# Hybrid decoder step: all four pages of a cache chunk asked for by SyncE's queue

## Chip, cores and metric

One core of a Trainium2 chip runs the whole step. The metric is the device time of one execution, in microseconds (us); before the change three runs gave 1616.37, 1621.77 and 1623.61 us, median 1621.77 us.

## The reference, cut to what matters

One layer of a decoder: 256 prompt tokens and 8 sample sequences of 4 new tokens each, D = 1024. An adaptive norm and one input projection feed two attention branches of 8 heads by 64: a stick-breaking one (no softmax) and a block-sparse softmax one (MoBA). The sample tokens also attend to 1024 past rows per sequence, which lie in paged caches: 8 pages of 128 rows per sequence, four caches (keys and values of either branch), and a page table says which page is which. After that come gates, an output projection, and a mixture of 32 experts, top 4.

```python
def gather_pages(cache, layer, page_table):
    rows = cache[layer, page_table]
    db, n_p, ps, h, d = rows.shape
    return rows.reshape(db, n_p * ps, h, d)

# per sample sequence, stick-breaking branch
z = q @ [k_past, k_new]; a = stick_breaking_weights(z)
o = a[..., :past] @ v_past + a[..., past:] @ v_new
```

## The kernel before, in words

All weights of the attention half and all cache pages come through one ring of four slots of 1 MB (`ring`, SLOTS = 4). A list `stream` (L383 to L450) gives the order: 36 weight chunks, then 64 page chunks, each of which holds four pages (HALF = 4) of 128 rows by 512 numbers, 256 KB a page; then the last weights. The page chunks come in eight stages of eight: keys and values of four groups, in the order of L438: K1, K2, V1, K3, V2, K4, V3, V4 (K1 is the key stage of group 0, V1 the value stage of group 0, and so on). In V4 a weight chunk of the gates stands behind each pair of page chunks (L441, L442).

SyncE (SP) walks the stream (L508 to L524). For a page chunk it first reads page numbers out of the table in SBUF into registers (`value_load`, L513), then waits until the chunk that held the slot has been used (`used`, L516), then issues the page DMAs (L524). Before the change it does so for pages 0 and 1 of each chunk; GpSimd (POOL) does the same for pages 2 and 3 (`load_pages`, L602 to L613), with its own reads (L608), its own wait and its own DMAs (L613). Two sets of semaphores count arrivals: `landed` for SP's half, `paged` for POOL's. TensorE (PE) waits for both in `await_chunk` (L477).

In a key stage (`scores`, L1776) PE transposes each chunk's four pages (`turn_keys`, L1753, matmuls of line L1761), ScalarE and VectorE copy them out, and PE multiplies with the queries (`row_scores`, L1766). In a value stage (`values`, L1807) PE takes two chunks together, so that two slots come free at once. Matmuls proper all have the line L1583, that of a helper. Between stages there are stretches in which PE waits for the weights of attention from ScalarE and VectorE.

On POOL, four calls of `load_pages` stand between its other work: padding queries (`pad_queries`, L626) and writing new rows to the outputs (`rows_out_of`, L622; issued on lines L623 and L624). The two outputs mb_v and sb_k stand behind the pages of K1. Expert weights follow after the ring is done (L526 to L542), into a buffer that lies over the ring, on SP's queue.

```python
pages = [sp.value_load(ptab[0:1, at + j:at + j + 1], ...) for j in range(HALF // 2)]   # L513
if n >= SLOTS:
    sp.wait_ge(used, n - SLOTS + 1)                                                    # L516
for j, page in enumerate(pages):                                                       # L522
    src = cache[0, bass.ds(page, 1)].rearrange("a p h d -> (a p) (h d)")
    sp.dma_start(slot4(n)[:, j, :], src).then_inc(landed[n % SLOTS], 16)               # L524
```

Of the kernel before, what the change touches and what calls it, by code (L numbers as in the profile page):

```python
# [39 lines left out]
HALF = PAGES // 2  # L40
# [25 lines left out]
SLOTS = 4  # L66
# [12 lines left out]
def gu_used(it, j):  # L79

    if not isinstance(it, int) or it == 0:
        return it * EXP_CHUNKS + (j + 1)
    return it * EXP_CHUNKS - DN_CHUNKS + j + 1
# [58 lines left out]
def build(nc, t, o):  # L142
    ctx = ExitStack()
    with ctx:
        def sb(name, shape, dt=F32):
            return ctx.enter_context(nc.sbuf_tensor(name, shape, dt))

        def sem(name):
            return ctx.enter_context(nc.semaphore(name))
# [20 lines left out]
        ptab = sb("ptab", [1, NSEQ * PAGES], I32)  # L170
# [16 lines left out]
        def c3(ap, b):  # L187
            return ap.rearrange("p (a b) -> p a b", b=b)
# [136 lines left out]

        in_const, in_c, in_gain, in_x, in_misc, in_pt = sem("in_const"), sem("in_c"), sem("in_gain"), sem("in_x"), sem("in_misc"), sem("in_pt")
        landed = [sem(f"landed{s}") for s in range(SLOTS)]
        paged = [sem(f"paged{s}") for s in range(SLOTS)]
        used = sem("used")
        mix_high, mix_low, halves_used = sem("mix_high"), sem("mix_low"), sem("halves_used")  # L330
        hp_high, hp_low, op_high, op_low = sem("hp_high"), sem("hp_low"), sem("op_high"), sem("op_low")
# [51 lines left out]
        stream, mod_chunk = [], {}  # L383
# [21 lines left out]
        for at, c in enumerate(PROJ):  # L405
            for kh in range(2):
# [3 lines left out]
                n = AHEAD + BETWEEN * (2 * at + kh)  # L410
# [6 lines left out]
        page_chunk, GATE_END, BRANCH_END = {}, [], []  # L417
# [31 lines left out]
        for c in range(2):  # L449
            add_cols(w_out, 512 * c)  # L450
        NSTREAM = len(stream)
        lands, total, paged_total = [], [0] * SLOTS, [0] * SLOTS
        for n, item in enumerate(stream):
            total[n % SLOTS] += 16 * (HALF // 2 if item[0] == "pages" else 1)
            paged_total[n % SLOTS] += 16 * (HALF // 2 if item[0] == "pages" else 0)
            lands.append((total[n % SLOTS], paged_total[n % SLOTS] if item[0] == "pages" else 0))


        MIX = [n for n, item in enumerate(stream) if item[0] == "w4"]
# [11 lines left out]
        def slot(n):  # L471
            return ring[:, n % SLOTS, :]

        def slot4(n):
            return c3(ring[:, n % SLOTS, :], 512)

        def await_chunk(eng, n):  # L477
            eng.wait_ge(landed[n % SLOTS], lands[n][0])
            if lands[n][1]:
                eng.wait_ge(paged[n % SLOTS], lands[n][1])  # L480


        OUT_END = [BRANCH_END[-1] + 2 * (c + 1) for c in range(2)]
# [22 lines left out]
        @block.sync  # L506
        def _(sp):
            for n, item in enumerate(stream):  # L508
                if item[0] == "pages":
                    _, cache, at = item  # L510
                    if stream[n - 1][0] != "pages":
                        sp.wait_ge(in_pt, 16)
                    pages = [sp.value_load(ptab[0:1, at + j:at + j + 1], min_val=0, max_val=cache.shape[1] - 1)  # L513
                             for j in range(HALF // 2)]
                if n >= SLOTS:
                    sp.wait_ge(used, n - SLOTS + 1)  # L516
                if item[0] == "w":
                    sp.dma_start(slot(n), item[1]).then_inc(landed[n % SLOTS], 16)
                elif item[0] == "w4":
                    sp.dma_start(slot4(n), item[1]).then_inc(landed[n % SLOTS], 16)  # L520
                else:
# [4 lines that stand above are left out]
            def load_gate_up(it, e):  # L526
                for j in range(GU_CHUNKS):
                    if not isinstance(it, int) or it:
                        sp.wait_ge(chunks_used, gu_used(it - 1, j))
                    else:  # L530
                        sp.wait_ge(used, min(NSTREAM - SLOTS + j + 1, NSTREAM))
                    src = w_gu[bass.ds(e, 1), :, j, :].rearrange("a p n -> (a p) n")
                    sp.dma_start(wide[:, j, :], src).then_inc(expert_in[j], 16)  # L533

            def load_down(it, e):
                for j in range(DN_CHUNKS):
                    if not isinstance(it, int) or it:
                        sp.wait_ge(chunks_used, dn_used(it - 1, j))
                    else:
                        sp.wait_ge(used, NSTREAM)  # L540
                    src = w_dn[bass.ds(e, 1), :, j, :].rearrange("a p n -> (a p) n")
                    sp.dma_start(wide[:, GU_CHUNKS + j, :], src).then_inc(expert_in[GU_CHUNKS + j], 16)  # L542

            def load_bias(it, e):
                if not isinstance(it, int) or it:
                    sp.wait_ge(bb_ready, it)
                sp.dma_start(bgrow[0:1, :], t["b_gu"][0, bass.ds(e, 1), :]).then_inc(brow_in, 16)

            load_bias(0, 0)
            load_gate_up(0, 0)  # L550
            load_down(0, 0)
            sp.wait_ge(ids_ready, 1)
            before = 0
            for it in range(1, NE + 1):
                if it < NE:
                    e = sp.value_load(eid[0:1, RANKS[it]:RANKS[it] + 1], min_val=0, max_val=NE - 1)
                    load_bias(it, e)
                    load_gate_up(it, e)
                if it > 1:
                    load_down(it - 1, before)  # L560
                before = e
            most = sp.value_load(cnt_i[0:1, 0:1], min_val=0, max_val=NTOK + CAP - CAP // 4)
            with sp.Fori(1, NT) as tp:
                with sp.If(most > tp * CAP):
                    with sp.Fori(0, NE) as r:
                        e = sp.value_load(eid[0:1, bass.ds(r, 1)], min_val=0, max_val=NE - 1)
                        it = tp * LATE + r
                        load_bias(it, e)
                        load_gate_up(it, e)
                        load_down(it, e)  # L570
                sp.nop()
            sp.nop()

            sp.wait_ge(back_in, 1)
            for i, (a, n) in enumerate(TILES):
                sp.wait_ge(chunks_used, gu_used(NE - 1, 2 * i + 1))
                sp.dma_start(wide[0:n, 2 * i:2 * i + 2, :].rearrange("p s c -> p (s c)"),
                             Y4[TOPK * a:TOPK * (a + n), :].rearrange("(p k) n -> p (k n)", k=TOPK)).then_inc(back[i], 16)
            for i, (a, n) in enumerate(TILES):
                sp.wait_ge(y_ready, i + 1)  # L580
                dst = o["y_prompt"][0, a:a + n, :] if i < 2 else o["y_sample"].rearrange("b t n -> (b t) n")
                sp.dma_start(dst, base[0:n, i, :]).then_inc(y_out, 16)
            sp.wait_ge(y_out, 16 * NT)
# [3 lines left out]
        def _(pool):  # L587
# [11 lines left out]
            pool.dma_start(wr[:, :, :], t["w_router"][0].rearrange("(k p) e -> p k e", p=P)).then_inc(in_misc, 16)  # L599
            pool.memset(QP, 0.0).then_inc(qp_zero, 1)  # L600

            def load_pages(a, b):  # L602

                for n in range(a, b):
                    if stream[n][0] != "pages":
                        continue
                    _, cache, at = stream[n]
                    pages = [pool.value_load(ptab[0:1, at + j:at + j + 1], min_val=0, max_val=cache.shape[1] - 1)  # L608
                             for j in range(HALF // 2, HALF)]
                    pool.wait_ge(used, n - SLOTS + 1)  # L610
                    for j, page in enumerate(pages):
                        src = cache[0, bass.ds(page, 1)].rearrange("a p h d -> (a p) (h d)")
                        pool.dma_start(slot4(n)[:, HALF // 2 + j, :], src).then_inc(paged[n % SLOTS], 16)  # L613

            def mix_lows(a, b):
                for h in range(a, b):
                    pool.wait_ge(mix_high, h + 1)
# [23 lines left out]
            pool.wait_ge(proj_free, PROJ.index(V_SB) + 1)  # L641
            rows_out_of(o["sb_v_prompt"], o["sb_v_sample"], vn[0], out_rows)

            pool.wait_ge(in_pt, 16)
            first = page_chunk["k", 0, 0]
            load_pages(first, first + SLOTS - 1)
            pool.wait_ge(qp_zero, 1)
            pool.wait_ge(tr_free, 9)
            pad_queries(0)
            load_pages(first + SLOTS - 1, first + 8)  # L650
            rows_out_of(o["mb_v_prompt"], o["mb_v_sample"], vn[1], out_rows)
            rows_out_of(o["sb_k_prompt"], o["sb_k_sample"], natks, out_rows)
            load_pages(first + 8, page_chunk["k", 2, 0])
            pool.wait_ge(s_fill, 2)
            pool.wait_ge(qp_ready, 1)
            pad_queries(1)
            load_pages(page_chunk["k", 2, 0], page_chunk["v", 3, 7] + 1)
            pool.wait_ge(mix_low, 32)
            mix_lows(32, 2 * len(MIX))
            pool.wait_ge(x1_ready, 2)  # L660
# [1449 lines left out]
```

## Time and profile before

| what | value |
| --- | --- |
| runs | 1616.37, 1621.77, 1623.61 us |
| profiled execution | 1619.32 us, span in the profile 1617.6 us |
| PE busy | 1380.0 us (85% of the span) |
| mean granted TensorE clock | 0.913 of full speed |
| page stages | from about 179 to about 443 us of the span |
| SP's and POOL's page DMAs | 128 each, 256 KB each |

A span is counted from the first to the last instruction; the execution is longer by what lies around it. "Busy" is time with an instruction in the engine. On a queue (SPq, POOLq) a duration is what the issuing sequencer took, not the transfer; the transfer's end is the landing. The granted clock is the share of TensorE's full speed (2.4 GHz) that the chip gave; 0.5 is 1.2 GHz.

### The profile page before, as it was taken

Reading aid. Unit: us, or ns where it says so; the run is one execution under the profiler, and the core shown is the slowest. Engines: PE = TensorE matmul, PEld = TensorE weight load, DVE = VectorE, ACT = ScalarE, POOL = GpSimd, SP = SyncE. Lnnn points to the kernel's source line nnn. Section 1 sums busy time; section 2 is a strip of 40 time slices with the busy share of each in tenths; the row PEclk is TensorE's granted clock in tenths of the full one; section 3 lists DMA queues with packets and bytes.
Section 4 is the critical chain, followed back from the end, with each engine's and each line's share of the span. In section 5 each row is a group of like instructions: output and inputs, shape, how many; then the busy total and the mean of one; then the engine's idle time right before and its main releaser. Section 6 shows DMA issues by size and latency. Waiting matters only on the chain.

```text
span 1617.6 us, 21742 instructions
## 1 busy us (share of the span) xinstructions
PE 1380.0 (85%) x8299; PEld 723.4 (45%) x8299; DVE 398.6 (25%) x759; ACT 282.7 (17%) x496; POOL 293.9 (18%) x288
## 2 busy tenths in 40 slices
PE   4799977788899578999999898899999889986667
PEld 2457753353699444444434443343444334332222
DVE  2358235553122532121111102111111211110103
ACT  1213444343233200111000101100010110000000
POOL 1336523222276010101001110100111010010000
PEclk9899989898999778998999899999989999977777
DMA  9665778776744637999999999999999999999974
GB/s 331 263 259 174 263 276 291 257 288 216 278 157 149 274 131 270 420 420 421 421 421 420 421 420 420 420 415 419 413 420 418 411 420 394 422 419 419 420 294 166
DMA packets 110253, 547.08 MB, mean 338 GB/s; under 512 B 14576, under 2 KB 14696, under 8 KB 57603
## 3 DMA queue, kind: packets, MB, share of 16 engines
q1 hardware_dynamic: 92704, 496.93, 77.0%
q0 software_dynamic: 16544, 45.72, 7.7%
q10 hardware_dynamic: 898, 3.01, 0.5%
q8 instruction: 67, 1.10, 0.3%
q14 instruction: 40, 0.32, 0.1%
HBM read 540.35 MB, written 13.63 MB: 342 GB/s over the span
## 4 chain that ended last, share of the span: by engine, by line
PE 54%; DMA 34%; DVE 5%; ACT 3%; SPq 2%; issue 1%; POOL 1%; ACTq 0%; POOLq 0%; DVEq 0%
PE PS L1583 48%; DMA wide<-in_w_down 19%; DMA wide<-in_w_gu 10%; PE PS L1761 4%; DMA ring<-in_w_in 3%; SPq L533 1%; DMA arena<-in_g_norm 1%; DMA ring<-in_cache_sb_v 1%; POOL WL L619 1%; PE PS L1937 1%; SPq L542 1%; ACT WL L770 0%; PE PS L1956 0%; PE PS L1737 0%; DMA ring<-in_w_ada 0%
## 5 line engine op out<-in xcount | busy, mean ns | idle before, releaser
L1583 PE MATMUL PS<-wide,arena 128*32 128x256 f32 (+2 forms) x4416 | 786.2, 512 | 101.8 <-DMA wide<-in_w_down 52.2
L1583 PEld LDWEIGHTS PS<-wide,arena 128*32 128x32 f32 (+2 forms) x4416 | 314.2, 141 | 546.2 <-issue 384.6
L687 POOL DMA_INDIRECT choice_rows<-arena,rows_of x31 | 31.8, 1026 | 693.7 <-ACT arena L1037 447.5
L619 POOL TENSOR_TENSOR WL<-ring,WL 128x1024 fp32r<-128x1024 f32 x48 | 119.6, 2506 | 132.9 <-ACT WL L770 132.8
L1583 PE MATMUL PS<-WH,WL 128*128 128x288 f32 x768 | 106.0, 299 | 6.3 <-DVEq L1340 3.1
L1583 PEld LDWEIGHTS PS<-WH,WL 128*128 128x128 f32 x768 | 104.2, 190 | 10.2 <-DVEq L1340 3.4
L1494 DVE TENSOR_SCALAR arena<-PS 128x256 f32<-128x256 f32 (+1 forms) x23 | 12.2, 529 | 346.6 <-PE PS L1583 346.6
L1583 PE MATMUL PS<-WL,WH 128*128 128x512 f32 (+1 forms) x288 | 74.4, 421 | 12.2 <-POOL WL L619 6.7
L770 ACT ACTIVATE WL<-ring 128x1024 fp32r<-128x1024 f32 x56 | 58.1, 1055 | 149.7 <-DMA ring<-in_w_in 92.7
L1045 ACT ACTIVATE arena<-arena 128x256 f32<-128x256 f32 (+1 forms) x23 | 11.5, 500 | 367.8 <-DVEq L1495 367.8
L1583 PE MATMUL PS<-ring,arena 128*32 128x512 f32 x256 | 61.4, 656 | 16.8 <-DMA ring<-in_cache_sb_v 13.7
L1761 PE MATMUL PS<-cst,ring 128*128 128x128 f32 x512 | 64.9, 283 | 12.5 <-ACT arena L863 6.5
L1761 PEld LDWEIGHTS PS<-cst,ring 128*128 128x128 f32 x512 | 58.1, 145 | 31.1 <-issue 25.9
L1583 PEld LDWEIGHTS PS<-WL,WH 128*128 128x128 f32 (+1 forms) x288 | 50.1, 176 | 39.3 <-DVE WH L1154 7.2
L1472 DVE TENSOR_TENSOR arena<-PS,arena 128x512 f32<-128x512 f32 x9 | 6.2, 692 | 245.8 <-PE PS L1583 245.8
L1019 ACT ACTIVATE arena<-arena 128x512 f32<-128x512 f32 x18 | 11.3, 630 | 280.8 <-DVEq L1474 268.3
L1457 DVE COPY small<-PS 128x1 f32<-128x1 f32 x32 | 5.1, 159 | 185.8 <-PE PS L1583 184.0
L1583 PE MATMUL PS<-arena 128*32 128x32 f32 (+5 forms) x392 | 42.1, 413 | 9.7 <-ACT arena L889 6.1
L668 POOL PARTITION_BROADCAST arena<-arena x9 | 20.7, 2296 | 160.4 <-issue 160.4
L678 POOL DMA_INDIRECT arena<-token_rows,rows_of x32 | 33.9, 1059 | 65.6 <-DVE rows_of L1464 38.2
L1583 PEld LDWEIGHTS PS<-ring,arena 128*32 128x32 f32 x256 | 14.9, 120 | 57.0 <-issue 57.0
L1956 PE MATMUL PS<-cst,arena 128*128 128x128 f32 x136 | 27.7, 324 | 12.2 <-DVE arena L1488 12.2
(280 smaller groups left out, 1120.5 us busy)
## 6 DMA issues: line engine op xcount, KB each, us to landing
wide<-in_w_gu SPq DMA_DIRECT2D x256, 1024.0 KB, 23.5
wide<-in_w_down SPq DMA_DIRECT2D x128, 1024.0 KB, 25.0
ring<-in_w_ada SPq DMA_DIRECT2D x24, 1024.0 KB, 7.1
ring<-in_w_in SPq DMA_DIRECT2D x20, 1024.0 KB, 7.9
ring<-in_cache_sb_k SPq DMA_DIRECT2D x32, 256.0 KB, 4.3
ring<-in_cache_sb_k POOLq DMA_DIRECT2D x32, 256.0 KB, 5.4
ring<-in_cache_sb_v SPq DMA_DIRECT2D x32, 256.0 KB, 4.3
ring<-in_cache_sb_v POOLq DMA_DIRECT2D x32, 256.0 KB, 4.8
```

The costliest lines, as they stand in the source:

```text
L533: sp.dma_start(wide[:, j, :], src).then_inc(expert_in[j], 16)
L542: sp.dma_start(wide[:, GU_CHUNKS + j, :], src).then_inc(expert_in[GU_CHUNKS + j], 16)
L619: pool.tensor_tensor(low, raw_half(h), high.bitcast(F32), ALU.subtract).then_inc(mix_low, 1)
L668: pool.partition_broadcast(bb, bgrow[0:1, :], P).then_inc(bb_ready, 1)
L678: pool.indirect_dma_start(XR[it % 2 if isinstance(it, int) else 0][:, 0:D // n], None, H2.rearrange("t (h n) -> (t h) n", h=n), bass.Indir ...
L687: pool.indirect_dma_start(Y4.rearrange("t (h n) -> (t h) n", h=n), bass.IndirectOffsetOnAxis(ap=rows_of[:, at, 0:1], axis=0), YB[it % 2 if ...
L770: act.activation(mix_part(h)[0], raw_half(h), ACT.Copy).then_inc(mix_high, 1)
L1494: chain(TS(g, PS[:, 0, 0:w], LIMIT, None, ALU.min))
L1583: return T.matmul(out, lhsT, rhs, start=start, stop=stop, skip_group_check=True)
L1761: last = T.transpose(PS[:, key_bank(tp), p * P:(p + 1) * P], slot4(chunk)[:, pg, p * P:(p + 1) * P], ident)
L1937: last = T.transpose(PS[:, 6 + k // 4, (k % 4) * P:(k % 4 + 1) * P], rows[:, k * P:(k + 1) * P], ident)
L1956: last = T.transpose(PS[:, 2 + h, k * P:(k + 1) * P], cols[:, at % 2::2], ident)
```

## The change

SP reads all four page numbers of a chunk and issues all four page DMAs, all counted by `landed`. POOL's `load_pages`, its four calls, its wait for the page table and the semaphores `paged` are gone.

```diff
@@ sync
                     pages = [sp.value_load(ptab[0:1, at + j:at + j + 1], min_val=0, max_val=cache.shape[1] - 1)
-                             for j in range(HALF // 2)]
+                             for j in range(HALF)]
@@ build
-        lands, total, paged_total = [], [0] * SLOTS, [0] * SLOTS
+        lands, total = [], [0] * SLOTS
         for n, item in enumerate(stream):
-            total[n % SLOTS] += 16 * (HALF // 2 if item[0] == "pages" else 1)
-            paged_total[n % SLOTS] += 16 * (HALF // 2 if item[0] == "pages" else 0)
-            lands.append((total[n % SLOTS], paged_total[n % SLOTS] if item[0] == "pages" else 0))
+            total[n % SLOTS] += 16 * (HALF if item[0] == "pages" else 1)
+            lands.append(total[n % SLOTS])
@@ await_chunk
-            eng.wait_ge(landed[n % SLOTS], lands[n][0])
-            if lands[n][1]:
-                eng.wait_ge(paged[n % SLOTS], lands[n][1])
+            eng.wait_ge(landed[n % SLOTS], lands[n])
@@ gpsimd
-            def load_pages(a, b):
...
-            pool.wait_ge(in_pt, 16)
-            first = page_chunk["k", 0, 0]
-            load_pages(first, first + SLOTS - 1)
             pool.wait_ge(qp_zero, 1)
             pool.wait_ge(tr_free, 9)
             pad_queries(0)
-            load_pages(first + SLOTS - 1, first + 8)
             rows_out_of(o["mb_v_prompt"], o["mb_v_sample"], vn[1], out_rows)
             rows_out_of(o["sb_k_prompt"], o["sb_k_sample"], natks, out_rows)
-            load_pages(first + 8, page_chunk["k", 2, 0])
             pool.wait_ge(s_fill, 2)
             pool.wait_ge(qp_ready, 1)
             pad_queries(1)
-            load_pages(page_chunk["k", 2, 0], page_chunk["v", 3, 7] + 1)
```

## Rows read from the trace of the kernel before

**Rows 1.** The page: its head, and the shares of the chain that ended last.

```profile
span 1617.6 us, 21742 instructions
...
PE 54%; DMA 34%; DVE 5%; ACT 3%; SPq 2%; issue 1%; POOL 1%; ACTq 0%; POOLq 0%; DVEq 0%
```

**Rows 2.** Windows by stage (V1, K3, K4, V3, V4), columns as in the first line.

```profile
core 0: us, PE busy (x) PEld busy (x) DVE busy (x) ACT busy (x) POOL busy (x), PEclk, DMA share, GB/s
...
237.20:268.80 31.60, 22.25 (x122) 8.47 (x120) 15.66 (x21) 15.13 (x22) 9.70 (x23) 0.89 0.69 240
268.80:293.90 25.10, 23.50 (x231) 16.26 (x229) 11.07 (x16) 11.00 (x26) 9.60 (x18) 1.00 1.00 360
...
326.80:351.90 25.10, 23.50 (x231) 16.26 (x229) 11.07 (x16) 11.00 (x26) 9.87 (x18) 1.00 0.99 366
351.90:385.60 33.70, 28.15 (x155) 12.23 (x151) 18.94 (x42) 14.40 (x47) 6.58 (x12) 0.90 0.60 209
385.60:443.40 57.80, 48.94 (x285) 33.47 (x286) 10.71 (x9) 17.88 (x30) 10.16 (x14) 0.91 0.68 241
```

**Rows 3.** PE's timeline in K3 and K4: start us, us, instruction.

```profile
277.36 1.97 PE L1761 MATMUL PS<-cst,ring 128*128 128x128 f32 x16
...
280.26 1.97 PE L1761 MATMUL PS<-cst,ring 128*128 128x128 f32 x16
...
346.98 1.97 PE L1761 MATMUL PS<-cst,ring 128*128 128x128 f32 x16
```

**Rows 4.** Waits of PE on the ring: us in total, times, longest us.

```profile
PE PS L1583 <- DMA ring<-in_cache_sb_v: 13.7, 2, 6.9
...
PE PS L1583 <- DMA ring<-in_cache_mb_v: 3.1, 2, 2.0
```

**Rows 5.** Waits of SP's queue on the page line: us in total, times, longest us.

```profile
SPq L524 <- PE PS L1583: 110.0, 35, 12.6
...
SPq L524 <- PE PS L1761: 23.0, 7, 5.8
```

**Rows 6.** Line L513, SP's page numbers: count, ns min/median/max, first and last start.

```profile
L513 SPq TENSOR_LOAD <-ptab x128: 264/268/1337, 145.7 to 421.3; - x128
L513 SPq FUSED_REGOPS  x128: 147/152/181, 146.2 to 421.6; - x128
```

**Rows 7.** Line L524, SP's page DMAs of one cache, same columns.

```profile
L524 SPq DMA_DIRECT2D ring<-in_cache_sb_k x32: 332/333/1307, 152.2 to 224.3; - x32
```

**Rows 8.** SP's timeline at V1's last four chunks: start us, us, instructions.

```profile
246.34 7.36 SPq L524 DMA_DIRECT2D ring<-in_cache_sb_v  x8
```

**Rows 9.** Line L524 from 209 to 210.5 us: one chunk's two DMAs.

```profile
L524 SPq DMA_DIRECT2D ring<-in_cache_sb_k x2: 332/332/332, 209.4 to 209.9; - x2
...
DMA to landing us min/median/max: 2.7/2.8/2.9
```

**Rows 10.** SP's timeline at the fifth chunk of K1: start us, us, instructions.

```profile
181.57 0.85 SPq L524 DMA_DIRECT2D ring<-in_cache_sb_k  x2
```

**Rows 11.** DMA issues: out<-in, queue, count, KB each, median us to landing.

```profile
ring<-in_cache_sb_k SPq DMA_DIRECT2D x32, 256.0 KB, 4.3
ring<-in_cache_sb_k POOLq DMA_DIRECT2D x32, 256.0 KB, 5.4
...
ring<-in_w_out SPq DMA_DIRECT2D x4, 1024.0 KB, 5.0
```

**Rows 12.** Line L623, outputs on POOL.

```profile
L623 POOL DMA_DIRECT2D out_mb_v_prompt<-arena x1: 732/732/732, 191.5 to 191.5; - x1
L623 POOL DMA_DIRECT2D out_sb_k_prompt<-arena x1: 752/752/752, 192.7 to 192.7; - x1
```

**Rows 13.** Line L524 from 192.6 to 201 us.

```profile
L524 SPq DMA_DIRECT2D ring<-in_cache_sb_k x6: 332/333/1307, 192.7 to 200.0; - x6
```

**Rows 14.** Line L513 from 193.5 to 199 us.

```profile
L513 SPq TENSOR_LOAD <-ptab x4: 269/720/887, 194.5 to 198.8; - x4
```

**Rows 15.** Line L520 in V4, the gates' weights.

```profile
L520 SPq DMA_DIRECT2D ring<-in_w_in x4: 389/432/433, 385.6 to 426.3; - x4
...
DMA to landing us min/median/max: 6.7/7.6/8.1
```

More of the change, by code:

```diff
@@ L327, in build @@
         landed = [sem(f"landed{s}") for s in range(SLOTS)]
-        paged = [sem(f"paged{s}") for s in range(SLOTS)]
         used = sem("used")
@@ L600, in _ @@
             pool.memset(QP, 0.0).then_inc(qp_zero, 1)
-            def load_pages(a, b):
[L604 to L613, printed above, removed]
             def mix_lows(a, b):
```

## The prediction

> **What bounds the kernel now.** I start with the page: the profiled execution has a span of 1617.6 us, and the chain that ended last is PE for 54% and DMA for 34% [rows 1]. The change touches only the page stages, so the chain as a whole says little; I go on to the windows by stage. In a key stage PE is busy 23.5 of 25.1 us at full clock [rows 2]: PE bounds it. The timeline shows the rhythm: transposes of one chunk begin at 277.36, those of the next at 280.26, so PE takes **2.9 us a chunk** [rows 3]. In V1 it is busy for 22 of 32 us only [rows 2]; its waits on pages add up to 13.7 + 3.1 us, in four waits [rows 4]. So today the pages come in time in the key stages, and cost 16.8 us in the value stages. Last I read SP's queue: on the page line it waited 110.0 + 23.0 = 133 us for slots, in 42 waits [rows 5]. That is all the room it has.
>
> **The change part by part.**
>
> *SP's turn.* For each page SP does a table read of 0.268 us, a register operation of 0.152 [rows 6], a few short ones, and the DMA issue of 0.333 [rows 7]. What they make together is seen where SP runs without waiting: at 246.34, for V1's last four chunks, it issues eight DMAs, two a chunk, in 7.36 us [rows 8]. Within a chunk two issues are some 0.52 apart (209.4 to 209.9 [rows 9]) and the last takes 0.33, so three turns fill 7.36 - 0.85 = 6.5 us: 2.17 us for two pages, 1.08 for one. Four pages make a turn of **4.33 us**. Over 64 chunks the change adds 64 x 2.17 = 139 us to SP, which has 133 us of waiting to put it in. PE wants a chunk every 2.9 us in the key stages. So I expect SP to become the bound from the point where it first falls behind.
>
> *Where it falls behind.* The first four chunks of K1 are issued early, while PE still projects. The fifth is issued when its slot comes free, at 181.57 [rows 10], and PE's work before it is unchanged. From there SP needs 4.33 a chunk, and the slots come free faster. Up to the eighth chunk of K4 there are 3 + 5 x 8 = 43 turns: 181.57 + 43 x 4.33 = 367.8 us. SP waits in between only where PE keeps a chunk for more than four turns less the landing, 17.3 - 4.7 = 12.6 us. Between stages PE is held up, but SP by then is four chunks or less ahead, so I count nothing there, and up to 2 us for the upper bound.
>
> *Landing.* Two pages asked for 0.52 apart on an otherwise idle queue landed 2.7 and 2.9 us after their issues [rows 9], so some 0.65 to 0.7 apart; four pages: 2.7 + 3 x 0.67 = 4.7 us after the first issue. A whole megabyte in one DMA took 5.0 [rows 11], which agrees. So the eighth chunk of K4 lands at 372.5. Today PE begins on it at 346.98 [rows 3]. That makes **+25.5 us** at this point.
>
> *The outputs on POOL.* POOL now reaches the outputs mb_v and sb_k right after padding the queries, some 10 us sooner than 191.5 and 192.7 [rows 12]. Today, behind their issue, one of SP's page issues took 1.307 instead of 0.333 us [rows 13] and four table reads took 2.6 us together (0.269 + 0.887 + twice the median 0.72) instead of 1.07 [rows 14]: 2.5 us lost on SP, which are hidden in its waiting. After the change the same falls into the stretch where SP is the bound, or shortly before. Bounds 0 and 2.5; I take **+2.5**, since the outputs' own issue moves inside that stretch.
>
> *V3 and V4.* In V3 the prompt's work stands between the pairs: 33.7 us for eight chunks [rows 2] against SP's 8 x 4.33 = 34.6, with four of them fetched ahead; so no more is lost. In V4 PE waits for pages 3.1 us today [rows 4], because a gate chunk's megabyte is asked for by SP in between POOL's pages: such chunks land 6.7 to 8.1 us after issue [rows 15], alone 5.0 [rows 11]. After the change the four pages go first and land 4.7 us after the slot is free, the gate chunk some 2.2 us later in asking and 2 to 3 us quicker in landing. I take **-2.5** for V4; bounds 0 and -5.
>
> *POOL.* It loses 128 issues and reads; none of its other work was late because of them on the path, so nothing. Padding the second queries moves earlier too, and is needed only in K3. After V4 all is counted from the last chunk's use (the experts' loads start behind it), so the shift stays to the end.
>
> *Sum.* 25.5 + 2.5 - 2.5 = +25.5 us on the profiled execution's 1619.3: 1644.8. The median of the runs shown, 1621.8, is 2.5 us above that execution, which would give 1647.3; I give 1646.
>
> **A rule against it.** The row shows that a page costs 1.08 us to ask for on SP [rows 8] and lands 0.65 to 0.7 us behind the one before [rows 9], so asking is the dearer part. The Trainium skill (DMA: Bandwidth & Descriptors, section Issuing engines are not separate DMA queues) says that all issuing engines share the same DMA engines, so that several issuers save only the time to initiate a DMA, usually small beside the DMA itself. By that rule POOL's half would buy next to nothing, and the first rival below would hold; here the row is on the other side of that "usually".
>
> **The rivals.**
>
> *A: the landing decides, not the asking (faster).* POOL's pages land later than SP's, 5.4 against 4.3 us [rows 11]. If the last-landing half is what PE waits for, and SP can ask for four pages within PE's 2.9 us, the waits of 13.7 + 3.1 us [rows 4] go: 1619.3 - 16.8 = 1602.5. The four issues alone would fit (4 x 0.52 = 2.1 us), so it decides on the table reads: they stand ahead of the wait for the slot, and are free as long as SP waits there. For it speak SP's 133 us of waiting [rows 5]; against it, that its waiting is used up by 139 us of new work, and that at 246.34 it already runs back to back [rows 8].
>
> *B: the ring covers the key stages (slower, little).* If SP only loses where slots come free four at a time, as at 246.34, that is three turns of 2.17 more in V1 and in V2: 13 us, less 2.5 in V4: 1629.8. It would need PE to take 4.33 us or more a chunk in K1 to K4; 2.9 [rows 3] speaks against it.
>
> *C: the clock falls as well (slower, more).* V1 and V3, where PE waits, show a granted clock of 0.89 and 0.90, K3 and K4 1.00 [rows 2]. With PE at work 2.9 of each 4.33 us, stretches at 1.2 GHz may come into the key stages too. At that level a chunk takes at most 5.8 us, 1.45 more than SP's turn. While SP is ahead in the ring this is made up again; if it holds for half of K2 to K4, 12 chunks, and is not made up, it adds 17: 1662.
>
> **How the numbers follow.** The forecast gets 0.78, A 0.06, B 0.07, C 0.09. The forecast's own range: without the outputs' term and with 5 us back in V4, 1619.3 + 20.5 = 1639.8; with 2 us of waiting for slots, a turn longer by 0.1 (4.3 over 43 turns), 3 us of PE's lag at low clock and the median's 2.5, about 1659. To hold eight in ten it reaches on to B and C: 1630 to 1664. What a measurement of this kernel can tell from no change is about 0.5%, 8 us. A is faster by more; B lies just outside the bound, and a little less than it would be within: faster 0.05, same 0.06, slower 0.89.
>
> **What would show it.** Right: the eight-issue stretch on SP becomes 16 issues with 4.33 us a chunk; SP's waiting on the page line falls from 133 us to some 20 to 30, most of it ahead of the fifth chunk and in V4; PE's waits on pages rise from 17 to about 50 us, and now appear on L1761 as well; K3 and K4 grow from 25.1 to some 33 us each, V3 stays near 33.7; the last transposes of K4 begin near 375. Wrong: a turn on SP well below 4.33 us (reads and issues overlap), PE's key stages still at 2.9 us a chunk, or SP still waiting over 60 us between the fifth chunk of K1 and the end of K4. If the time is above 1660 with K stages past 35 us, it is the clock (C), seen in PEclk of those windows.

## The result, and the profile after

| | before | after |
| --- | --- | --- |
| median of six runs each, side by side | 1622.04 us | 1660.59 us |
| lowest to highest | 1616.37 to 1623.61 | 1654.35 to 1662.06 |
| profiled execution (span) | 1619.32 (1617.6) | 1656.23 (1654.4) |
| mean granted clock | 0.913 | 0.906 |

The change costs **38.5 us**: ratio 1.0241, 95% interval 1.022 to 1.0261. Of the span's 36.8 us nearly all lies in the page stages, as the windows show. First the page of the kernel after: its head, the chain that ended last by engine and by line (beside [rows 1]), and the pages' line among the DMA issues (beside [rows 11]).

```profile
span 1654.4 us, 21723 instructions
...
PE 46%; DMA 30%; SPq 13%; DVE 4%; issue 4%; ACT 2%; POOL 1%; ACTq 0%; DVEq 0%
PE PS L1560 43%; DMA wide<-in_w_gu 14%; DMA wide<-in_w_down 12%; SPq L520 5%; SPq L509 5%; DMA ring<-in_w_in 3%; SPq L529 2%; DMA arena<-in_x_sample 1%; SPq L538 1%; PE PS L1914 1%; POOL WL L602 1%; ACT WL L747 0%; DVE arena L1158 0%; DVE arena L1159 0%; PE PS L1933 0%
...
ring<-in_cache_sb_k SPq DMA_DIRECT2D x64, 256.0 KB, 3.3
```

SP's queue was 2% of the chain and is 13% now, with two page lines of equal weight, 5% each: L520 issues the pages, L509 reads their numbers. (Lines have moved: L513 is L509 now, L524 is L520, the gates' L520 is L516, the helper L1583 is L1560, L1761 is L1738.) A page, meanwhile, lands sooner after its issue than before (3.3 us at the median against 4.3 and 5.4 [rows 11]). So it is not the way from issue to landing that got longer. That points to the asking, which the experiments test.

The windows by stage of the kernel after, in the order K1, K2, V1, K3, V2, K4, V3, V4 (beside [rows 2]):

```profile
core 0: us, PE busy (x) PEld busy (x) DVE busy (x) ACT busy (x) POOL busy (x), PEclk, DMA share, GB/s
176.20:203.30 27.10, 21.36 (x180) 15.05 (x184) 11.06 (x16) 10.73 (x17) 3.75 (x12) 1.00 0.72 236
203.30:241.70 38.40, 28.27 (x277) 19.39 (x265) 16.13 (x21) 14.66 (x22) 0.00 (x0) 0.87 0.69 224
241.70:281.40 39.70, 27.86 (x122) 10.48 (x119) 15.65 (x21) 15.13 (x22) 1.32 (x8) 0.83 0.76 239
281.40:312.20 30.80, 23.82 (x231) 16.30 (x229) 11.06 (x16) 10.99 (x26) 0.00 (x0) 1.00 0.73 236
312.20:350.10 37.90, 26.90 (x128) 10.30 (x128) 16.47 (x30) 12.98 (x22) 0.00 (x0) 0.86 0.78 247
350.10:382.20 32.10, 24.52 (x224) 16.83 (x222) 11.06 (x16) 10.29 (x25) 0.00 (x0) 0.95 0.74 234
382.20:420.60 38.40, 30.99 (x155) 12.40 (x150) 18.94 (x42) 14.39 (x47) 0.00 (x0) 0.82 0.72 235
420.60:479.10 58.50, 49.29 (x289) 33.91 (x288) 10.71 (x9) 17.87 (x30) 3.91 (x2) 0.91 0.70 238
```

| stage | K1 | K2 | V1 | K3 | V2 | K4 | V3 | V4 | sum |
| --- | --- | --- | --- | --- | --- | --- | --- | --- | --- |
| before, us | 24.4 | 33.7 | 31.6 | 25.1 | 32.9 | 25.1 | 33.7 | 57.8 | 264.3 |
| after, us | 27.1 | 38.4 | 39.7 | 30.8 | 37.9 | 32.1 | 38.4 | 58.5 | 302.9 |

The stages give 38.6 us. K1 begins 2.9 us sooner than before (176.2 against 179.1), and what follows the pages takes 1.1 us more: 38.6 - 2.9 + 1.1 = 36.8. The 2.9 can't be credited to the change: over the kernels of this study the first transposes of K1 begin anywhere from 173.95 to 179.09 us, and e4 and e6b, which leave POOL its part, have 174.71 and 173.95. What to see in a row: K3's DMA share fell from 1.00 to 0.73 and its rate from 360 to 236 GB/s, while PE is busy for about as long as before (23.82 us against 23.50). Neither PE nor the DMA engines fill the stage any more.

What SP does is in its waits on the page line (beside [rows 5]), which fell from 133 to 25 us. They all lie ahead of K1's fifth chunk or in V4; between these SP waits for no slot.

```profile
SPq L520 <- PE PS L1560: 21.1, 7, 8.0
...
SPq L520 <- PE PS L1738: 4.0, 1, 4.0
```

And PE's waits on the ring (beside [rows 4]) rose from 17 to 42 us, and stand in the key stages too (L1738), where there were next to none:

```profile
PE PS L1560 <- DMA ring<-in_cache_sb_v: 17.9, 6, 4.0
PE PS L1738 <- DMA ring<-in_cache_mb_k: 13.0, 9, 3.3
PE PS L1738 <- DMA ring<-in_cache_sb_k: 7.8, 6, 2.8
...
PE PS L1560 <- DMA ring<-in_cache_mb_v: 3.5, 2, 3.3
```

SP's timeline (start us, us, instructions; beside [rows 8, 10]) shows the turn, the time from one chunk's first issue to the next chunk's: V1's last four chunks take 15.10 us, where two pages of each took 7.36.

```profile
178.73 0.33 SPq L520 DMA_DIRECT2D ring<-in_cache_sb_k  x1
...
253.48 15.10 SPq L520 DMA_DIRECT2D ring<-in_cache_sb_v  x16
...
372.34 0.33 SPq L520 DMA_DIRECT2D ring<-in_cache_mb_k  x1
...
376.62 42.39 SPq L520 DMA_DIRECT2D ring<-in_cache_mb_v  x40
```

Within a chunk the four issues take 3 x 0.52 + 0.33 = 1.9 us, so three turns fill 15.10 - 1.9 = 13.2: **4.40 us** a turn. That is a mean: by the starts of the issues in the trace two of these turns are 4.28 us and one is 4.64. The first row is the fifth chunk of K1, the third the eighth of K4. Of the 43 turns between them 29 take 4.28 to 4.35 us, 4.30 in the mean, and 14 take 4.53 to 6.26. The last row is the eight chunks of V3 and the first two of V4.

PE's timeline in K3 and K4 (beside [rows 3]) has lost its rhythm of 2.9: where a page was waited for (in brackets), a chunk now begins some 3.5 to 4.6 us behind the one before, at 362.15 even 6.2.

```profile
294.32 1.97 PE L1738 MATMUL PS<-cst,ring 128*128 128x128 f32 x16 [1.34 <-DMA ring<-in_cache_mb_k]
298.03 1.97 PE L1738 MATMUL PS<-cst,ring 128*128 128x128 f32 x16 [0.75 <-DMA ring<-in_cache_mb_k]
302.60 1.97 PE L1738 MATMUL PS<-cst,ring 128*128 128x128 f32 x16 [1.61 <-DMA ring<-in_cache_mb_k]
...
362.15 3.38 PE L1738 MATMUL PS<-cst,ring 128*128 128x128 f32 x16 [3.29 <-DMA ring<-in_cache_mb_k]
...
377.28 1.97 PE L1738 MATMUL PS<-cst,ring 128*128 128x128 f32 x16 [0.56 <-DMA ring<-in_cache_mb_k]
...
414.40 6.24 PE L1560 MATMUL PS<-ring,arena 128*32 128x512 f32 x16 [3.31 <-DMA ring<-in_cache_mb_v]
```

### The profile page after: what moved, and what is told of

Read it like the earlier page. It is cut to its first block, busy times and chain, and to the rows that moved or that the text cites. A ratio compares the mean times of both kernels' runs of the same rounds, so it can differ in the third digit from the quotient of the medians.

```text
span 1654.4 us, 21723 instructions
## 1 busy us (share of the span) xinstructions
PE 1395.3 (84%) x8299; PEld 727.3 (44%) x8299; DVE 396.4 (24%) x759; ACT 282.8 (17%) x496; POOL 222.6 (13%) x160
## 4 chain that ended last, share of the span: by engine, by line
PE 46%; DMA 30%; SPq 13%; DVE 4%; issue 4%; ACT 2%; POOL 1%; ACTq 0%; DVEq 0%
PE PS L1560 43%; DMA wide<-in_w_gu 14%; DMA wide<-in_w_down 12%; SPq L520 5%; SPq L509 5%; DMA ring<-in_w_in 3%; SPq L529 2%; DMA arena<-in_x_sample 1%; SPq L538 1%; PE PS L1914 1%; POOL WL L602 1%; ACT WL L747 0%; DVE arena L1158 0%; DVE arena L1159 0%; PE PS L1933 0%
## 5 line engine op out<-in xcount | busy, mean ns | idle before, releaser
L1560 PE MATMUL PS<-wide,arena 128*32 128x256 f32 (+2 forms) x4416 | 790.6, 515 | 99.0 <-DMA wide<-in_w_gu 56.3
L1560 PEld LDWEIGHTS PS<-wide,arena 128*32 128x32 f32 (+2 forms) x4416 | 315.5, 141 | 545.3 <-issue 378.9
L1560 PE MATMUL PS<-WH,WL 128*128 128x288 f32 x768 | 108.4, 303 | 9.7 <-ACT arena L905 4.0
L1560 PEld LDWEIGHTS PS<-WH,WL 128*128 128x128 f32 x768 | 106.6, 195 | 13.7 <-ACT arena L905 4.9
L1738 PE MATMUL PS<-cst,ring 128*128 128x128 f32 x512 | 66.6, 287 | 30.9 <-DMA ring<-in_cache_mb_k 13.0
L1560 PE MATMUL PS<-ring,arena 128*32 128x512 f32 x256 | 72.9, 722 | 21.5 <-DMA ring<-in_cache_sb_v 17.9
L1738 PEld LDWEIGHTS PS<-cst,ring 128*128 128x128 f32 x512 | 59.6, 148 | 50.4 <-DMA ring<-in_cache_mb_k 18.6
L1560 PE MATMUL PS<-WL,WH 128*128 128x512 f32 (+1 forms) x288 | 70.0, 402 | 12.8 <-DVE WH L1131 6.4
L1560 PEld LDWEIGHTS PS<-WL,WH 128*128 128x128 f32 (+1 forms) x288 | 47.1, 166 | 37.7 <-DVE WH L1131 7.3
L1560 PE MATMUL PS<-arena 128*32 128x32 f32 (+5 forms) x392 | 41.2, 406 | 9.8 <-ACT arena L866 6.1
L1560 PEld LDWEIGHTS PS<-ring,arena 128*32 128x32 f32 x256 | 17.8, 129 | 70.5 <-issue 70.5
L1231 DVE COPY arena<-PS 128x512 f32<-128x512 f32 x32 | 22.0, 691 | 64.6 <-PE PS L1738 64.5
```

The lines of the kernel that those rows point to most:

```text
L1231: V.tensor_copy(KT(tp // HALF % 8)[:, :, (tp % HALF) * P:(tp % HALF + 1) * P], c3(PS[:, key_bank(tp), :], P)).then_inc(kt_dve, 1)
L1560: return T.matmul(out, lhsT, rhs, start=start, stop=stop, skip_group_check=True)
L1738: last = T.transpose(PS[:, key_bank(tp), p * P:(p + 1) * P], slot4(chunk)[:, pg, p * P:(p + 1) * P], ident)
```

## The experiments

The theory: SP's turn, that is what it does for four pages between two waits, is the bound from the fifth chunk on. It falls if the turn can be shortened without moving anything back to POOL and the time stays; or if two kernels with the same turn and different owners of the transfers differ as before and after do. The rivals: four pages on one queue land later than two and two (rival L of the expectations); the clock; the outputs that moved (rival O). Each time is compared with the kernel before, run beside it on the same chip (1619.94, 1618.6 and 1618.83 us in the three batches).

**e1, one read for four numbers** (kernel after; the range checks stay).

```diff
-                    pages = [sp.value_load(ptab[0:1, at + j:at + j + 1], min_val=0, max_val=...) for j in range(HALF)]
+                    _, pages = nc.values_load_multi_w_load_instructions(
+                        ptab[0:1, at:at + HALF], engines=(mybir.EngineType.SP,), min_val=0, max_val=...)
```

> The changed kernel, but SP reads the four page numbers of a chunk with one table read instead of four; the range checks on each number stay. Theory 1 (SP's turn, reads plus issues, is the bound): the turn falls by three reads of 0.27 us plus gaps, from 4.29 to about 3.4 us a chunk; that is still over PE's 2.9, but near it, so K3 takes 26 to 28 us instead of 30.8 and the whole 1628 to 1642 us. Rival L (the landing of four pages on one queue is the bound, some 5.5 us after the first issue): the landing is untouched, so the time stays within 8 us of 1660 and K3 near 31.

Measured: 1631.89 us, ratio 1.0075 (1.0051 to 1.0099). SP's timeline at the same four chunks, then SP's waits:

```profile
243.53 12.20 SPq L520 DMA_DIRECT2D ring<-in_cache_sb_v  x16
```

```profile
SPq L520 <- PE PS L1560: 49.7, 14, 6.9
...
SPq L520 <- PE PS L1738: 7.6, 2, 4.8
```

The turn is (12.20 - 1.9) / 3 = 3.43 us, 0.87 less than most turns of the kernel after (4.30); three reads less of 0.268 us are 0.80 of that. SP waits 57 us again, and 26.5 of the 38.5 us are back (12.0 are left). The same four DMAs go through the same queue. One forecast missed: by PE's timeline K4 takes 28.0 us here but K3 still 30.9, with page waits of 3.5 us and a granted clock of 0.94 in it.

**e1b, one read and no range checks** (kernel after; the registers are taken as they are read).

```diff
+                        ptab[0:1, at:at + HALF], engines=(mybir.EngineType.SP,), ...,
+                        skip_runtime_bounds_check_because="...")
```

> As with one read for four numbers, and without the range checks on them. Theory 1: the turn falls to one read and four issues, about 2.4 us, below PE's 2.9; SP waits for slots again (over 80 us on the page line), PE's key stages are back at 25 us, and since all pages of a chunk are asked for within 2.1 us the time is that of the kernel before or better, 1605 to 1625 us. Rival L: still within 8 us of 1660.

Measured: 1621.15 us, ratio 1.001 (0.9988 to 1.0032): the whole loss is gone, with all 256 pages on SP. SP's timeline; SP's waits; PE's longest waits on the ring:

```profile
244.60 9.44 SPq L521 DMA_DIRECT2D ring<-in_cache_sb_v  x16
```

```profile
SPq L521 <- PE PS L1561: 94.3, 33, 12.1
...
SPq L521 <- PE PS L1739: 19.5, 6, 5.8
```

```profile
PE PS L1561 <- DMA ring<-in_cache_sb_v: 15.7, 2, 8.3
```

The turn is (9.44 - 1.9) / 3 = 2.5 us, under PE's 2.9, and SP waits 114 us again. Most turns are a little shorter, 2.39 by the starts of the issues, against 3.43 in e1: the four checks cost SP some 1.0 us a chunk. Nor is it the kind of queue: POOL's pages came by one that the page of the profile calls software_dynamic, and here all pages come by SP's hardware_dynamic one, as in the kernel after. But PE's two waits in V1 and V2 are no shorter than before the change (13.7, [rows 4]). That speaks against rival A's price, and e6b takes it up.

**e2, no reads at all** (kernel after; the look-up in the page table is left out, each chunk takes pages in the order of the cache, as many bytes).

```diff
-                    pages = [sp.value_load(ptab[0:1, at + j:at + j + 1], ...) for j in range(HALF)]
+                    pages = [at + j for j in range(HALF)]
```

> The changed kernel with page numbers fixed at build time: the look-up in the page table is left out, the same number of pages of the same size is loaded. Theory 1: a turn is four bare issues, about 1.5 us; time as with one read and no check or a few us less, 1600 to 1622. Rival L: 1650 or more, since all four pages still come by one queue.

Measured: 1621.27 us in one run; SP's timeline:

```profile
241.31 8.18 SPq L519 DMA_DIRECT2D ring<-in_cache_sb_v  x16
```

16 issues in 8.18 us; by their starts the three turns are 1.79, 1.90 and 2.25, 2.0 in the mean (about 1.5 was expected). Four issues alone keep up with PE, and the transfers of one queue do too. Shortening the turn from 2.5 to 2.0 gains nothing more. What carried the turn past PE's pace was reading and checking the numbers.

**e5, the two outputs later** (kernel after; POOL waits until K1's fourth chunk is used before them).

```diff
+            pool.wait_ge(used, page_chunk["k", 0, 4])
             rows_out_of(o["mb_v_prompt"], o["mb_v_sample"], vn[1], out_rows)
```

> The changed kernel, with POOL's outputs mb_v and sb_k held back until K1's fourth chunk is used, about where they stood before the change. Theory 1 with the outputs' term: the long turns of SP at K1's fifth and sixth chunk (6.26 and 5.30 us) move some 8 us later but stay, because SP is the bound there as well; the time stays within 4 us of the changed kernel. Rival O (the outputs issued earlier are what costs): at least 10 us come back, 1650 or less.

Measured: 1659.76 us, ratio 1.0241 (1.0196 to 1.0286): no gain. The slow reads were moved, not removed. SP's reads (count, ns min/median/max, first and last start) at the start of K1 in the kernel after, with its page issues, then the reads of e5 at the old place and at the new:

```profile
L509 SPq TENSOR_LOAD <-ptab x3: 264/754/1500, 180.9 to 183.7; - x3
...
L520 SPq DMA_DIRECT2D ring<-in_cache_sb_k x7: 332/333/1352, 178.7 to 186.0; - x7
```

```profile
L509 SPq TENSOR_LOAD <-ptab x4: 262/266/278, 181.1 to 182.8; - x4
...
L509 SPq TENSOR_LOAD <-ptab x5: 261/264/906, 187.0 to 194.1; - x5
...
L520 SPq DMA_DIRECT2D ring<-in_cache_sb_k x5: 333/607/1307, 187.8 to 194.8; - x5
```

SP's slow reads and issues stand behind POOL's issues of the outputs in both kernels (from 177.6 to 180.1 us after the change, from 186.6 to 189.1 in e5); why they are slow no run shows. As SP is the bound at both places, it costs about the same at both: turns of 6.26 and 5.30 us after the change, one of 7.01 in e5, against 4.30.

**e3, the reads alone** (kernel before; SP reads all four numbers and issues its two).

```diff
-                             for j in range(HALF // 2)]
+                             for j in range(HALF)]
...
-                    for j, page in enumerate(pages):
+                    for j, page in enumerate(pages[:HALF // 2]):
```

> The kernel before, but SP reads all four page numbers of a chunk and still issues only two DMAs; POOL does its half as before. The reads alone, with nothing moved in the DMA queues. Theory 1 (SP's turn): a turn of 4 x 0.55 + 2 x 0.52 = 3.25 us, a little under the 3.43 of the kernel with one read for four numbers, so 5 to 12 us slower than before, 1625 to 1634, with K3 and K4 near 28 us. Rival L (landing on one queue): no change from before.

Measured: 1625.41 us, ratio 1.0047 (1.0029 to 1.0065). SP's timeline, then its waits:

```profile
246.19 11.03 SPq L524 DMA_DIRECT2D ring<-in_cache_sb_v  x8
```

```profile
SPq L524 <- PE PS L1583: 55.0, 16, 9.9
...
SPq L524 <- PE PS L1761: 9.9, 3, 5.0
```

A turn of (11.03 - 0.85) / 3 = 3.39 us, with POOL still carrying its half: slower by 6.8 us, though no transfer has moved. The reads take 68 of SP's 133 us of waiting.

**e4, three pages on SP, one on POOL** (kernel before).

```diff
+SP_PAGES = 3
...
-                             for j in range(HALF // 2)]
+                             for j in range(SP_PAGES)]
...
-                             for j in range(HALF // 2, HALF)]
+                             for j in range(SP_PAGES, HALF)]
```

> The kernel before, with three pages of a chunk asked for by SP and one by POOL. Theory 1: SP's turn is 3 x 1.08 = 3.25 us as with the two extra reads, POOL's is 1.2, so the same 5 to 12 us slower than before, 1625 to 1634. Rival L: three of four pages on one queue cost some three quarters of the 38 us, 1640 to 1655.

Measured: 1632.06 us, ratio 1.0084 (1.006 to 1.0108). SP's timeline:

```profile
247.28 11.46 SPq L525 DMA_DIRECT2D ring<-in_cache_sb_v  x12
```

The turn is (11.46 - 1.37) / 3 = 3.36 us (three issues take 2 x 0.52 + 0.33 = 1.37), and SP's waits are 69 us, both near e3's; the time is 6.7 us more. e1, with 3.43, is at 1631.89. So at a turn of 3.4 the turn does not tell the time to better than some 7 us. Where e3 saves them wasn't found.

**e6b, two and two, with one read each and no checks** (kernel before; both queues). It gives rival A its best case: asking made as quick as it gets.

```diff
+                        ptab[0:1, at:at + HALF // 2], engines=(mybir.EngineType.SP,), ...,
+                        skip_runtime_bounds_check_because="...")
...
+                        ptab[0:1, at + HALF // 2:at + HALF], engines=(mybir.EngineType.Pool,), ...,
+                        skip_runtime_bounds_check_because="...")
```

> The kernel before, still split between SP and POOL, with one read for each queue's two page numbers and no range check. Theory 1: SP's turn falls from 2.17 to some 1.35 us, POOL's from 2.29 to some 1.5; both are far below PE's 2.9 already, so only the chunks of V1 and V2 that are asked for four at a time come sooner, by a microsecond or two each: 0 to 6 us faster than before, 1614 to 1622. If asking were what PE waits for in V1 and V2, its 14 us of waits there would fall to under 8.

Measured: 1618.4 us, ratio 1.0001 (0.9986 to 1.0017). SP's timeline; SP's waits; PE's wait:

```profile
241.13 5.86 SPq L525 DMA_DIRECT2D ring<-in_cache_sb_v  x8
```

```profile
SPq L525 <- PE PS L1585: 148.9, 41, 14.2
...
SPq L525 <- PE PS L1763: 28.6, 8, 6.5
```

```profile
PE PS L1585 <- DMA ring<-in_cache_sb_v: 15.1, 2, 8.1
```

SP's turn fell to 1.55 us (the mean of the three by the issues' starts; the last of the four chunks took 1.2 us instead of 0.85) and SP waits 177 us for slots. PE's two waits in V1 and V2 stay at 15 us; under 8 was named for the case that asking is what PE waits for there. Quicker asking did not take them; more slots, or slots given back sooner, might, and wasn't tried.

**e7, every number read twice** (kernel after): a longer turn still, to see whether the time goes on with it, and whether the clock adds its own.

```diff
-                             for j in range(HALF)]
+                             for j in list(range(HALF)) * 2][HALF:]
```

> The changed kernel, with every page number read twice by SP: four more table reads a chunk that nothing uses. Theory 1: the turn grows by 4 x 0.55 = 2.2 us to 6.5, and as SP waits for slots only 25 us in the changed kernel, nearly all of 61 x 2.2 = 134 us is paid; 105 to 130 us over the changed kernel after what V4's slack hides, 1765 to 1790 us; K3 and K4 near 50 us. Rival L (landing): no change, 1655 to 1665.

Measured: 1771.34 us, ratio 1.0932 (1.0828 to 1.1035). SP's timeline at three chunks of V1, SP's waits on the page line, and PE at half clock:

```profile
291.15 15.21 SPq L520 DMA_DIRECT2D ring<-in_cache_sb_v  x12
```

```profile
SPq L520 <- PE PS L1560: 2.3, 2, 1.8
```

```profile
349.52 3.67 PE L1738 MATMUL PS<-cst,ring 128*128 128x128 f32 x16 [4.00 <-DMA ring<-in_cache_mb_k]
```

The turn is (15.21 - 1.9) / 2 = 6.65 us, 2.25 more than after the change. From K1's fifth chunk to V3's last are 51 turns; by the issues' starts they take 339.8 us here and 229.8 after the change, 110.0 of the 110.7 us between the medians. Where the transposes take 3.67 instead of 1.97 us the granted clock is 0.50, that is 1.2 GHz, and PE still waits ahead of them. So the counting of turns needs next to nothing for the clock here.

The turns and the times side by side:

| kernel | who asks | SP's turn, us (mean of the turns shown) | most turns where SP does not wait, us | against before, us |
| --- | --- | --- | --- | --- |
| e6b | SP 2, POOL 2 | 1.55 | 1.53 | -0.2 |
| e2 | SP 4 | 2.0 | 1.80 | +1.3 |
| before | SP 2, POOL 2 | 2.17 | 2.17 | 0 |
| e1b | SP 4 | 2.5 | 2.39 | +1.2 |
| e4 | SP 3, POOL 1 | 3.36 | 3.23 | +13.5 |
| e3 | SP 2, POOL 2 (SP reads 4) | 3.39 | 3.26 | +6.8 |
| e1 | SP 4 | 3.43 | 3.43 | +12.0 |
| after | SP 4 | 4.40 | 4.30 | +38.5 |
| e7 | SP 4 | 6.65 | 6.50 | +152.5 |

Up to 2.5 us nothing is seen, from 3.4 on the time is longer: the knee lies between these, and so do PE's 2.9 us a chunk [rows 3]. No kernel beat the one before.

## Why the prediction was right, and where its sizes were off

**The bound: right.** SP's turn became what PE waits for, as the forecast said, and the signs it named are there: 16 issues where there were eight, SP's waits at 25 us (20 to 30 named), PE's waits at 42 (about 50) with L1738 among them, K3 and K4 at 30.8 and 32.1 (about 33), K4's last transposes at 377.28 (near 375). e1b and e2 undo the loss by the turn alone. The time, 1660.59, is 14.6 us above the 1646 given, in the range but near its end. The forecast's own part of the range is missed: it was to end at about 1659, a sum in which the median's 2.5 us stand twice (1647.3 has them already), so at 1656.6. What holds 1660.59 is the stretch added for the rivals. Three terms were too small.

**The turns: 4.9 us short.** From 178.73 to 372.34 the 43 turns took 193.6 us; 43 x 4.33 = 186.2 and the outputs' 2.5 were predicted, 188.7. The plain turn was right: 29 turns take 4.28 to 4.35 us. The outputs' term was about right: three reads took 1.50 + 0.75 + 0.26 us instead of 3 x 0.268, and an issue 1.35 instead of 0.33, 2.7 us in all. What the sum lacked are the other 12 turns, of 4.53 to 5.76 us: they are 5.5 us longer than 12 x 4.33. In four of them one page issue takes 0.56 to 1.798 us, the longest at 204.6, while POOL sends nothing; eight are some 0.3 us longer without a slow issue. The cause of either is open. The landing, 377.28 - 372.34 = 4.9 against 4.7, was right, with some luck: the two pages it was scaled from [rows 9] were not alone, POOL asked for its two at 209.85 and 210.44. Counted from the first of these issues, which came 2.8 us earlier than before the change, K4's end is late by 30.3 + 2.8 = 33.1 us (28.0 predicted).

**V3 at nothing: the step that failed, 4.7 us.** The prediction held SP's 8 x 4.33 = 34.6 us against a stage of 33.7 and took the first four chunks as "fetched ahead". But by its own numbers little of that lead was left: the first issue for V3 would come at 367.8 + 4.33 + 2.5 = 374.6, 5.3 us ahead of the stage, then at 351.9 + 28.0 = 379.9. The trace has it at 376.62, 5.6 us ahead of the stage (341.42 against 351.9 before: 10.5). From there ten chunks go out in 42.39 us, back to back, (42.39 - 1.9) / 9 = 4.5 a turn. The eighth is asked for from 408.52 on, the last of its pages lands at 414.3, and PE's last pair begins at 414.40 after a wait of 3.31. That is 32.2 us into the stage. Before it was 30.0 us into it, without a wait:

```profile
381.92 3.63 PE L1583 MATMUL PS<-ring,arena 128*32 128x512 f32 x16
```

So 2.2 of the 4.7 us are SP's lateness: a buffer's lead is spent once, and the sum counted it again in V3. The other 2.6 are the clock: the pair itself takes 6.24 us at a granted clock of 0.57, where it took 3.63 at 1.00. The prediction had that effect in rival C and in its range, but at nothing in V3.

**V4 at -2.5: wrong, +0.7 was measured.** The wait that the term took away is gone: PE's 3.1 us on pages no longer stand in V4. But the gates did not come 2 to 3 us quicker (landings of 6.6 to 7.7 us against 6.7 to 8.1 [rows 15]), and another wait was right behind. PE's timeline in V4, then ScalarE's:

```profile
460.96 8.03 PE L1560 MATMUL PS<-WH,WL 128*128 128x288 f32 x48 [3.98 <-ACT arena L905]
```

```profile
456.46 2.00 ACT L747 ACTIVATE WL<-ring 128x1024 fp32r<-128x1024 f32 x2 [10.07 <-DMA ring<-in_w_in]
...
459.78 1.13 ACT L905 ACTIVATE arena<-PS 128x1152 f32<-128x1152 f32 x1
```

PE waits for the gates' sigmoid (L905), which stands on ScalarE behind the conversion of the third gate chunk, which waits for that chunk's DMA. That conversion begins 35.9 us into V4; before it was 422.27 - 385.6 = 36.7. PE's row before the change:

```profile
426.77 6.66 PE L1583 MATMUL PS<-WH,WL 128*128 128x288 f32 x48 [1.49 <-ACT arena L928]
```

So PE came sooner and waited 4.0 us there instead of 1.5: of 3.1 us of page waits, 2.5 became gate waits. And the 48 matmuls behind the wait take 8.03 us at a granted clock of 0.81 instead of 6.66 at 1.00, 1.4 more. -3.1 + 2.5 + 1.4 = 0.8, near the 0.7. The question "what is late next" was asked of the transfer, but not of PE's next operand.

The sum: 28.0 as predicted for the turns, the landing and the outputs, 4.9 + 0.2 more for these, 4.7 for V3 and 0.7 for V4 make 38.5, the stages' 38.6 but for rounding. That the medians lie 38.5 apart too is chance: the profiled executions differ by 36.9, since K1 began earlier in the later one.

**The rivals.** A fell: quick asking by one queue (e1b) and by two (e6b) both leave the 15 us in V1 and V2. Its price of 16.8 us counted as asking what is landing. B fell: K3 and K4 grew by 5.7 and 7.0 us. C saw something true: the granted clock falls from 0.89 to 0.83 in V1, from 0.90 to 0.82 in V3 and from 1.00 to 0.95 in K4 [rows 2], where the transposes at 362.15 take 3.38 us. It was worth some 4 us, in V3 and V4 (above), not the 17 that C asked. In the key stages it decides nothing: K3 lost 5.7 us with the clock at 1.00, K4's end hangs on SP's issues, and e7 needs next to nothing for it.

**The rule.** Of the Trainium skill's sentence (DMA: Bandwidth & Descriptors, section Issuing engines are not separate DMA queues), that several issuers save only the time to initiate a DMA, usually small beside the DMA itself, the runs bear out the first half: with asking made cheap, one queue (e1b, ratio 1.001) and two (e6b, 1.0001) come to the same time within the intervals. The "usually small" does not hold here: asking took 1.1 us a page, a page landed 0.65 to 0.7 us behind the one before, and POOL's half of the asking was worth 38.5 us.

## What to carry to other kernels

Count for each queue its whole turn per piece of work, register reads and checks included, and hold it against the consumer's pace in the fastest stage: here a turn below that pace cost nothing and one above it was paid for, 12.0 us at 3.43 and 38.5 at 4.40 against a pace of 2.9. A ring's lead covers the difference once only, so a later stage must not be costed as if it still had it. And price the clock behind a wait near a stage's end: in V3 it was half of the loss. Before a second queue is added or taken away, shorten the turn: one read that fills four registers, without the checks, did on one queue what two did.

## What the runs showed of the hardware

One read from SBUF filled all four registers of a chunk (e1), so the turn fell by 0.87 us; without the range checks of four registers it fell by 1.0 more (e1b). A DMA issue on SP, 0.333 us at the median [rows 7], took 1.35 us, and a table read of 0.268 up to 1.5, in the few us behind POOL's issues of the outputs; the slow ones went with the outputs when these were moved (e5). An issue of 1.798 us at 204.6 had no output near it. And a 256 KB page landed in 3.3 us at the median, where SP's took 4.3 and POOL's 5.4 before [rows 11]. It isn't the one queue that does it: with the same 256 pages on SP and a turn of 2.5 us (e1b) the medians of the four caches are 4.0 to 4.6. In these kernels the slower the asking, the sooner a page lands (3.5 to 3.7 us at a turn of 3.43, 3.3 to 3.4 at 4.40), so a short landing is no sign of health here. Last, the same 16 matmuls of a value pair took 3.63 us at a granted clock of 1.00 and 6.24 at 0.57, behind a page wait of 3.31 us.
